# Gate and up in half banks: three products of 256 columns in place of one of 512 and one of 256

## The chip, the cores and the metric

The kernel runs on one core of a Trainium2 chip. What counts is the device time of one execution in microseconds (us), lower being better. TensorE (PE in the profile) makes the matrix products; its weight loads have rows of their own (PEld). VectorE is DVE, ScalarE is ACT, GpSimd is POOL, and SyncE (SP) issues the loads of the weights.

## What is computed

One layer of a decoder trunk over 256 tokens and 1024 channels: RMSNorm, a combined projection, three kinds of attention, a gated merge, an output projection, a residual, and then a SwiGLU feed-forward part. The change is in the first half of the last line but one:

```
h = rms_norm(x, pre_ffn_g[l])
f = (jax.nn.silu(h @ w_ffn_gate[l]) * (h @ w_ffn_up[l])) @ w_ffn_down[l]
x = x + rms_norm(f, post_ffn_g[l])
```

`w_ffn_gate` and `w_ffn_up` are 1024 x 2816, `w_ffn_down` is 2816 x 1024, all float32.

## The kernel before

**Precision.** TensorE takes operands in a rounded float32 form (fp32r). Each factor is therefore split into a high part and the rest: `xh` and `xl` for the activations, `wh` and `wl` for the weights. A product of two factors is the sum of three products: high by high, high by low, low by high. ACT makes the high part of each half unit of weights by a rounding copy (L522, `hi`), and DVE makes the low part by a subtraction (L854 and L856, `lo`).

**Feed-forward stage.** Gate and up run over 11 blocks of 256 features (`GU_BLOCKS`, `GU_W`). The first block, here block 0, is computed with tokens on partitions, the other ten (blocks 1 to 10, `i` in the code) with features on partitions: the weights are the stationary operand and the 256 tokens are the moving one. Blocks 1 and 2 are written out, and the other eight stand in a loop that has two blocks in its body. A block is two groups `c` of 128 features, and a group is two steps of 512 of the 1024 channels, so a block is four steps `s` (`features_sub`). In a step, TensorE goes through four slices of 128 channels for gate (`gu` = 0) and then four for up (`gu` = 1).

PSUM tile `acc` has two pairs of banks; a group uses pair `1 - c`, one bank of 512 columns for gate and one for up. In the kernel before, the high weights of a slice are multiplied by `xlh[:, k]`, where `xl` (256 columns) and `xh` (256 columns) lie side by side: one product of 512 columns, L1616. The low weights are then multiplied by `xh` alone, onto the second 256 columns: L1618. So when a group ends, a bank holds two halves that have still to be added.

**After a group.** ACT copies the second halves of both banks to `glu` (`second_halves`, L786). DVE adds the first halves to them (`sums_features`, L1199; semaphore `halves_done`), and multiplies gate by the tokens' norm factor `rowr` (L1201; `gate_done`). ACT applies SiLU (L791), DVE multiplies by up (`products_features`, L1206; `prod_done`), and ACT and DVE split the result into `ah` and `al` for the down product. On both engines these instructions are put between the `hi` and `lo` of coming steps by an order that is written out by hand. TensorE starts a group only when the banks that it is to write are free: from block 2 on, it waits for `halves_done` of the group before last.

**Semaphores.** `mm_done` counts steps of TensorE. `acc0_done` counts blocks, at the point where a block's first bank is complete; in the feature blocks that is after the gate part (`gu` = 0) of a block's last step. It stands at 21, which is `B_GU + 1`, when block 0 is done, and becomes 22 near the end of block 1.

Of the kernel before, what the change touches and what calls it, by code (L numbers as in the profile page):

```python
# [27 lines left out]
ALU = mybir.AluOpType  # L28
ACT = mybir.ActivationFunctionType
# [3 lines left out]
SEQ = 256  # L33
TILES = SEQ // P
D = 1024
KD = D // P
# [25 lines left out]
B_ATT, B_MEMKV, B_TAIL, B_GATE, B_MOBA, B_MEM, B_GATE_NSA, B_NSA, B_MIX, B_GU, B_DOWN = 0, 4, 5, 6, 10, 12, 14, 16, 18, 20, 31  # L62
GU_BLOCKS, GU_W = 11, 256
U_GU, U_DOWN = 32, 54
UNITS = U_DOWN + 2 * KF // 4
V_GATE, V_MOBA, V_MEM, V_GATE_NSA, V_NSA, V_MIX, V_GU, V_DOWN = 24, 40, 42, 44, 52, 56, 2 * U_GU, 2 * U_DOWN
# [87 lines left out]
def build_layer(nc, a, out, g_scratch):  # L154
# [13 lines left out]
    with ExitStack() as ctx:  # L168
# [6 lines left out]
        def sem(name):  # L175
            return ctx.enter_context(nc.semaphore(name))
# [8 lines left out]
        xlh = sb("xlh", [P, KD, 2, SEQ], F32R)  # L185
        xl, xh = xlh[:, :, 0, :], xlh[:, :, 1, :]
# [59 lines left out]
        with late:  # L246
# [3 lines left out]
            with ExitStack() as early:  # L250
                tmp = sb("tmp", [P, TILES, SLICE], F32, early)
            glu = sb("glu", [P, TILES, 2, GU_W], F32, late)
            silu, act_tok = glu[:, :, 0, :], glu[:, :, 1, :]
            rowr = sb("rowr", [P, SEQ], F32, late)
# [3 lines left out]
        acc = psum("acc", [P, 2, TILES, 512])  # L258
# [9 lines left out]
        mm_done = sem("mm_done")  # L268
        acc0_done = sem("acc0_done")
# [30 lines left out]
        silu_done, prod_done, at_done, ah_done, al_done = (sem("silu_done"), sem("prod_done"), sem("at_done"),  # L300
                                                           sem("ah_done"), sem("al_done"))
        y_done, m_done = sem("y_done"), sem("m_done")

        rowr_pe, rowr_done, gate_done = sem("rowr_pe"), sem("rowr_done"), sem("gate_done")
        copy_done, halves_done = sem("copy_done"), sem("halves_done")

        x1_done, fin_done = [sem("x1_done0"), sem("x1_done1")], [sem("fin_done0"), sem("fin_done1")]

        sq_done, sum_done, scaled = sem("sq_done"), sem("sum_done"), sem("scaled")
# [1 line left out]
        block = ctx.enter_context(nc.Block())  # L311
# [195 lines left out]
        def _(act):  # L507
# [176 lines left out]
            for n in range(JOBS + 2):  # L684
# [4 lines left out]
                if n < JOBS:  # L689
# [5 lines left out]
                    for t in range(TILES):  # L695
                        lo, hic = prob_cols(kind, t)
                        ins = nc.scalar.activation(sx[:, n % 2, lo:hic], src[:, n % 2, lo:hic], ACT.Exp,  # L697
                                                   bias=jst[:, 1, n, t:t + 1], scale=SCALE,
                                                   accum_out=jst[:, 2, n, t:t + 1])
# [78 lines left out]
                act.wait_ge(at_done, 1)  # L778
                nc.scalar.activation(ah[:, 0:2, :], ptb[:], ACT.Copy).then_inc(ah_done, 1)

            def second_halves(i, c):

                act.wait_ge(mm_done, i * 4 + (V_GU + 2 * c + 2))
                if not isinstance(i, int) or i > 1:
                    act.wait_ge(al_done, 2 * i + (c - 2))
                nc.scalar.activation(glu[:, c], acc[:, 1 - c, :, SEQ:2 * SEQ], ACT.Copy).then_inc(copy_done, 1)  # L786

            def silu_features(i, c):

                act.wait_ge(gate_done, 2 * i + (c - 1))  # L790
# [7 lines left out]
            def ffn_act(i, j, parts=None):  # L798

                for s in range(4):  # L800
                    block, c = (i - 1, 1) if s < 2 else (i, 0)
                    if s % 2 == 0:
                        second_halves(block, c)
                    if parts is None:
                        ffn_hi(i, j, s)
                    elif s < len(parts):
                        hi_to(parts[s])
                    (silu_features, ah_features)[s % 2](block, c)
# [4 lines left out]
            act.wait_ge(rowr_pe, 1)  # L813
            nc.scalar.activation(rowr[:], sbank[:, 0, 0:SEQ], ACT.Copy).then_inc(rowr_done, 1)
            ah_turned()
            second_halves(1, 0)
            hi_to(FFN_PARTS[0][2])
            silu_features(1, 0)
            hi_to(FFN_PARTS[0][3])
# [5 lines left out]
            split[0] = V_GU + 4 * (GU_BLOCKS - 2) + FFN_AHEAD  # L825
            for i in (GU_BLOCKS - 2, GU_BLOCKS - 1):
                ffn_act(i, i % 2, [split[0] + s for s in range(4)])
            second_halves(GU_BLOCKS - 1, 1)
            hi_to(V_DOWN + FFN_AHEAD)
            silu_features(GU_BLOCKS - 1, 1)  # L830
            hi_to(V_DOWN + 1 + FFN_AHEAD)
# [14 lines left out]
        def _(dve):  # L846
# [155 lines left out]
            for i in range(HPG):  # L1002
                ins = nc.vector.tensor_scalar(hidv[:, :, i, 0:NCMP],
                                              hx[:, 2, 2 * NCMP:4 * NCMP].rearrange("p (g c) -> p g c", g=GROUPS),
                                              0.5, None, ALU.mult)
# [54 lines left out]
            for n in range(JOBS + 2):  # L1060
                if n < JOBS:
                    kind, h, _q, _k, bh = jobs[n]
# [3 lines left out]
                    else:  # L1066
# [8 lines left out]
                        for t in range(TILES):  # L1075
# [3 lines left out]
                            ins = nc.vector.reduce_max(jst[:, 0, n, t:t + 1], sx[:, n % 2, c0:c1], axis=AX)  # L1079
# [113 lines left out]
                nc.vector.tensor_tensor(al[:, 0:2, :], ptb[:].rearrange("p (k n) -> p k n", k=2),  # L1193
                                        ah[:, 0:2, :].bitcast(F32), ALU.subtract).then_inc(al_done, 1)

            def sums_features(i, c):

                dve.wait_ge(copy_done, 2 * i + (c - 1))
                nc.vector.tensor_tensor(glu[:, c], acc[:, 1 - c, :, 0:SEQ], glu[:, c], ALU.add).then_inc(halves_done, 1)  # L1199
                dve.wait_ge(halves_done, 2 * i + (c - 1))  # L1200
                nc.vector.tensor_tensor(silu[:, c], silu[:, c], rowr[:], ALU.mult).then_inc(gate_done, 1)  # L1201

            def products_features(i, c):

                dve.wait_ge(silu_done, 2 * i + (c + 1))
                nc.vector.tensor_tensor(act_tok[:, c], act_tok[:, c], silu[:, c], ALU.mult).then_inc(prod_done, 1)  # L1206

            def al_features(i, c):

# [4 lines left out]
            def ffn_dve(i, j, parts=None):  # L1214

                for s in range(4):
                    block, c = (i - 1, 1) if s < 2 else (i, 0)
                    if s % 2 == 0:
                        sums_features(block, c)
                    if parts is None:  # L1220
                        ffn_lo(i, j, s)
                    elif s < len(parts):
                        lo_to(parts[s])
                    (products_features, al_features)[s % 2](block, c)
# [2 lines left out]
            lo_to(V_GU + 4 + FFN_AHEAD + 1)  # L1227
            al_turned()
            dve.wait_ge(rowr_done, 1)
            sums_features(1, 0)  # L1230
            lo_to(FFN_PARTS[0][2])
            products_features(1, 0)
            lo_to(FFN_PARTS[0][3])
# [5 lines left out]
            split[0] = V_GU + 4 * (GU_BLOCKS - 2) + FFN_AHEAD  # L1239
            for i in (GU_BLOCKS - 2, GU_BLOCKS - 1):  # L1240
                ffn_dve(i, i % 2, [split[0] + s for s in range(4)])
            sums_features(GU_BLOCKS - 1, 1)
            lo_to(V_DOWN + FFN_AHEAD)
            products_features(GU_BLOCKS - 1, 1)
            lo_to(V_DOWN + 1 + FFN_AHEAD)
# [15 lines left out]
        def _(pe):  # L1261
# [347 lines left out]
            def features_sub(v, slot, c, half):  # L1609

                pe.wait_ge(lo_done, v + 1 + IN_PIECES)
                h, l = part_of(wh, slot), part_of(wl, slot)
                for gu in range(2):
                    for kk in range(4):
                        k = 4 * half + kk
                        nc.tensor.matmul(acc[:, 1 - c, gu], h[:, kk, gu], xlh[:, k].rearrange("p h n -> p (h n)"),  # L1616
                                         start=(k == 0), stop=False)
                        ins = nc.tensor.matmul(acc[:, 1 - c, gu, SEQ:2 * SEQ], l[:, kk, gu], xh[:, k], start=False, stop=(k == KD - 1))  # L1618
                    if gu == 0 and (c, half) == (1, 1):
                        ins.then_inc(acc0_done, 1)  # L1620
                ins.then_inc(mm_done, 1)

            def ffn_body(i, j, first):
                for s in range(4):
                    if first and s == 0:
                        free_acc(B_GU + 1)
                    elif first and s == 2:
                        pe.wait_ge(prod_done, 2)
                    elif s % 2 == 0:
                        pe.wait_ge(halves_done, 2 * i + (s // 2 - 3))  # L1630
                    slot = ring(4 * i + V_GU + s) if isinstance(i, int) else s
                    features_sub(i * 4 + (V_GU + s), slot, s // 2, s % 2)
                    if first and s == 0:
                        pe.wait_ge(rstd_done, 5)
                        for t in range(TILES):
                            r = rstd[:, 3, t:t + 1]
                            ins = nc.tensor.transpose(sbank[:, 0, P * t:P * t + P],
                                                      bass.AP(r.tensor, r.offset, [r.ap[0], [0, P]]), ident)
                        ins.then_inc(rowr_pe, 1)
                    if first and s == 1:  # L1640
                        pe.wait_ge(prod_done, 2)
                        for kk in range(2):
                            for t in range(TILES):
                                ins = nc.tensor.transpose(ptb[:, 256 * kk + P * t:256 * kk + P * t + P],
                                                          act_tok[:, t, P * kk:P * kk + P], ident)
                        ins.then_inc(at_done, 1)
# [7 lines left out]
                    ffn_body(it * 2 + (3 + j), 1 - j, False)  # L1654

            for n in range(2):
                pe.wait_ge(halves_done, 2 * (GU_BLOCKS - 1) - 1 + n)
                if n == 0:
                    pe.wait_ge(al_done, 2 * (GU_BLOCKS - 1) - 1)
                for i in range(11 if n == 0 else 8):  # L1660
                    v = V_DOWN + 11 * n + i
                    if n == 0 and i == 10:
                        pe.wait_ge(al_done, 2 * (GU_BLOCKS - 1) + 1)
                    sub(v, ring(v), (B_DOWN + n) % 2, ah, al, 2 * i, SLICE, i == 0, i == 10)
# [47 lines left out]
```

## Time and profile before

| | us |
|---|---|
| median of three runs of the kernel | 416.06 (415.95 to 416.11) |
| the profiled execution, from its first to its last instruction (span) | 414.5 |
| its TensorE busy | 406.9 (98%) |
| its DVE, ACT busy | 279.5 (67%), 244.3 (59%) |
| gate and up with features on partitions, blocks 1 to 10 | 235.1 to 348.8 |

Of the profiled execution only the span is given, and not a time of its own beside it; the runs' median is 1.6 us longer than that span, and a sum made on the span is carried to the median with these 1.6 us. A row of the trace gives an instruction's start, how long it lasted, its engine, its source line and its tiles. A product of TensorE lasts longer than the distance to the start of the next one, since products are pipelined; so the pace of TensorE is read from the distances between starts, here called slots.

### The profile page before, as it was taken

The numbers are of one execution on the slowest core, as the hardware profiler recorded it, in microseconds if no ns is written. First come the engines' busy times: TensorE is split into PE (matmuls) and PEld (weight loads), VectorE is DVE, ScalarE is ACT, GpSimd is POOL, SyncE is SP. The second block draws the span as 40 slices with busy tenths as digits, with TensorE's granted clock in tenths as the row PEclk, the third lists the DMA queues.
The fourth block names the chain that finished last, engine by engine and source line by source line (L and its number), as shares of the span: only waits on it lengthen the run. The fifth ranks groups of instructions, "written<-read, shape, count | busy, mean of one in ns | idle before, by whom it ended". The sixth has DMA issues, their size and how long they took to land.

```text
span 414.5 us, 6151 instructions
## 1 busy us (share of the span) xinstructions
PE 406.9 (98%) x2192; PEld 332.8 (80%) x2192; DVE 279.5 (67%) x504; ACT 244.3 (59%) x433; POOL 33.1 (8%) x72
## 2 busy tenths in 40 slices
PE   8999999999999999999999999999999999999994
PEld 4788788877777777778888888888888888888883
DVE  3863965877766789837759766777777777545434
ACT  5663973578767757644558864665555665545422
POOL 3120020021222112210000000000000000000000
PEclk9999999999999999999999999999999999999998
DMA  8999993637445323458565358366655556666002
GB/s 288 393 338 364 378 353 108 202 101 242 165 119 188 101 103 124 172 177 291 158 189 172 108 156 285 103 203 202 202 181 168 173 189 202 202 202 201 3 0 101
DMA packets 52401, 78.83 MB, mean 190 GB/s; under 512 B 2076, under 2 KB 29256, under 8 KB 52376
## 3 DMA queue, kind: packets, MB, share of 16 engines
q1 hardware_dynamic: 50472, 73.52, 53.8%
q0 software_dynamic: 1344, 4.43, 3.4%
q10 hardware_dynamic: 560, 0.56, 0.4%
q8 instruction: 14, 0.23, 0.2%
q14 instruction: 11, 0.09, 0.1%
HBM read 77.43 MB, written 1.07 MB: 189 GB/s over the span
## 4 chain that ended last, share of the span: by engine, by line
PE 90%; DMA 7%; DVE 1%; ACT 1%; issue 0%; ACTq 0%; DVEq 0%
PE acc L1616 18%; PE acc L1265 17%; PE acc L1267 16%; PE acc L1266 16%; PE acc L1618 9%; DMA raw<-in_w_in 5%; PE ob L1508 3%; PE sbank L1457 3%; PE ptb L1471 2%; DMA gx<-in_gx 2%; PE acc L1579 1%; PE acc L1580 1%; PE acc L1585 1%; DVE wl L856 1%; PE acc L1306 1%; PE acc L1310 0%
## 5 line engine op out<-in xcount | busy, mean ns | idle before, releaser
L522 ACT ACTIVATE wh<-raw 128x1024 fp32r<-128x1024 f32 (+1 forms) x126 | 130.3, 1045 | 49.1 <-PE acc L1267 30.9
L856 DVE TENSOR_TENSOR wl<-raw,wh 128x1024 fp32r<-128x1024 f32 (+1 forms) x86 | 102.1, 1199 | 49.1 <-ACT wh L522 48.9
L1616 PE MATMUL acc<-xlh,wh 128*128 128x512 f32 x320 | 113.3, 399 | 0.0
L1618 PE MATMUL acc<-xlh,wl 128*128 128x256 f32 x320 | 89.9, 281 | 0.0
L1265 PE MATMUL acc<-wh,xlh 128*128 128x512 f32 (+1 forms) x192 | 76.4, 398 | 0.5 <-DVE wl L856 0.5
L1267 PE MATMUL acc<-wh,xlh 128*128 128x512 f32 (+1 forms) x192 | 73.6, 383 | 0.0
L1266 PE MATMUL acc<-wl,xlh 128*128 128x512 f32 (+1 forms) x192 | 73.4, 382 | 0.0
L1616 PEld LDWEIGHTS acc<-xlh,wh 128*128 128x128 f32 x320 | 60.1, 188 | 14.9
L1618 PEld LDWEIGHTS acc<-xlh,wl 128*128 128x128 f32 x320 | 60.5, 189 | 0.0
L854 DVE TENSOR_TENSOR wl<-raw,wh 128x1024 fp32r<-128x1024 f32 x40 | 48.6, 1221 | 9.2 <-ACT wh L522 9.2
L1265 PEld LDWEIGHTS acc<-wh,xlh 128*128 128x128 f32 x192 | 36.1, 188 | 10.1 <-issue 4.0
L1267 PEld LDWEIGHTS acc<-wh,xlh 128*128 128x128 f32 x192 | 36.1, 188 | 7.2
L1266 PEld LDWEIGHTS acc<-wl,xlh 128*128 128x128 f32 x192 | 36.2, 188 | 6.1
L1265 PE MATMUL acc<-wh,ah 128*128 128x512 f32 x88 | 34.2, 389 | 0.0
L1266 PE MATMUL acc<-wl,ah 128*128 128x512 f32 x88 | 34.2, 389 | 0.0
L1267 PE MATMUL acc<-wh,al 128*128 128x512 f32 x88 | 34.2, 389 | 0.0
L786 ACT ACTIVATE glu<-acc 128x512 f32<-128x512 f32 x20 | 11.9, 597 | 27.2 <-PE acc L1618 27.2
L494 POOL TENSOR_SCALAR sx<-sx,jst 128x256 f32<-128x256 f32 (+1 forms) x48 | 20.2, 434 | 94.6 <-DVE jst L1091 52.7
L1199 DVE TENSOR_TENSOR glu<-acc,glu 128x512 f32<-128x512 f32 x20 | 13.8, 691 | 16.3 <-ACT glu L786 16.3
L697 ACT ACTIVATE sx<-sx,jst 128x128 f32<-128x128 f32 (+1 forms) x40 | 17.9, 450 | 8.1 <-DVE jst L1081 8.1
L1265 PEld LDWEIGHTS acc<-wh,ah 128*128 128x128 f32 x88 | 16.5, 188 | 3.5
L1266 PEld LDWEIGHTS acc<-wl,ah 128*128 128x128 f32 x88 | 16.5, 188 | 3.4
(211 smaller groups left out, 505.9 us busy)
## 6 DMA issues: line engine op xcount, KB each, us to landing
raw<-in_w_in SPq DMA_DIRECT2D x18, 1024.0 KB
raw<-in_w_ffn_gate SPq DMA_DIRECT2D x22, 512.0 KB
raw<-in_w_ffn_up SPq DMA_DIRECT2D x22, 512.0 KB
raw<-in_w_ffn_down SPq DMA_DIRECT2D x22, 512.0 KB
raw<-in_w_mix_out SPq DMA_DIRECT2D x4, 1024.0 KB
raw<-in_w_mem_kv SPq DMA_DIRECT2D x2, 1024.0 KB
raw<-in_w_nsa_o SPq DMA_DIRECT2D x2, 1024.0 KB
raw<-in_w_in SPq DMA_DIRECT2D x3, 512.0 KB, 7.2
```

The lines of the kernel that those rows point to most:

```text
L494: ins = nc.gpsimd.tensor_scalar(sx[:, n % 2, lo:hi], sx[:, n % 2, lo:hi], jst[:, 4, n, t:t + 1], 1.0, ALU.mult, ALU.mult)
L522: nc.scalar.activation(dst, src if features else src[:, :, 0:w], ACT.Copy).then_inc(hi_done, 1)
L697: ins = nc.scalar.activation(sx[:, n % 2, lo:hic], src[:, n % 2, lo:hic], ACT.Exp, bias=jst[:, 1, n, t:t + 1], scale=SCALE, accum_out=jst[ ...
L854: nc.vector.tensor_tensor(part_of(wl, k), src, part_of(wh, k).bitcast(F32), ALU.subtract).then_inc(lo_done, 1)
L856: nc.vector.tensor_tensor(wl[:, k, :, 0:w], src[:, :, 0:w], wh[:, k, :, 0:w].bitcast(F32), ALU.subtract).then_inc(lo_done, 1)
L1199: nc.vector.tensor_tensor(glu[:, c], acc[:, 1 - c, :, 0:SEQ], glu[:, c], ALU.add).then_inc(halves_done, 1)
L1265: nc.tensor.matmul(bank[:, 0:w], h[:, k, c], wh[:, slot, s, 0:w], start=first, stop=False)
L1266: nc.tensor.matmul(bank[:, 0:w], h[:, k, c], wl[:, slot, s, 0:w], start=False, stop=False)
L1267: return nc.tensor.matmul(bank[:, 0:w], l[:, k, c], wh[:, slot, s, 0:w], start=False, stop=last)
L1457: ins = nc.tensor.matmul(sbank[:, side, c0:c1], qt[half_rows(side), q, P * t:P * t + P], kt[half_rows(side), k, 0:c1 - c0], start=True, st ...
L1616: nc.tensor.matmul(acc[:, 1 - c, gu], h[:, kk, gu], xlh[:, k].rearrange("p h n -> p (h n)"), start=(k == 0), stop=False)
L1618: ins = nc.tensor.matmul(acc[:, 1 - c, gu, SEQ:2 * SEQ], l[:, kk, gu], xh[:, k], start=False, stop=(k == KD - 1))
```

## The change

The 512-column product is taken apart. Each slice now makes three products of 256 columns, and all three accumulate in the first 256 columns of the bank, so that nothing has to be added later. ACT's copy and DVE's addition go, with their semaphores. DVE's gate multiplication now reads PSUM directly, and so does its product with up. With that the banks are free only after this product, and TensorE waits for `prod_done` in place of `halves_done`. The diff, without the lines that only delete semaphores and calls of `second_halves`:

```diff
-            def second_halves(i, c):
-                act.wait_ge(mm_done, i * 4 + (V_GU + 2 * c + 2))
-                if not isinstance(i, int) or i > 1:
-                    act.wait_ge(al_done, 2 * i + (c - 2))
-                nc.scalar.activation(glu[:, c], acc[:, 1 - c, :, SEQ:2 * SEQ], ACT.Copy).then_inc(copy_done, 1)
...
-            def sums_features(i, c):
-                dve.wait_ge(copy_done, 2 * i + (c - 1))
-                nc.vector.tensor_tensor(glu[:, c], acc[:, 1 - c, :, 0:SEQ], glu[:, c], ALU.add).then_inc(halves_done, 1)
-                dve.wait_ge(halves_done, 2 * i + (c - 1))
-                nc.vector.tensor_tensor(silu[:, c], silu[:, c], rowr[:], ALU.mult).then_inc(gate_done, 1)
+            def gate_features(i, c):
+                if c == 0:
+                    dve.wait_ge(acc0_done, B_GU + 2)
+                dve.wait_ge(mm_done, i * 4 + (V_GU + 2 * c + 2))
+                if not isinstance(i, int) or (i, c) != (1, 0):
+                    dve.wait_ge(prod_done, 2 * i + c - 1)
+                if not isinstance(i, int) or i > 1:
+                    dve.wait_ge(ah_done, 2 * i + (c - 2))
+                nc.vector.tensor_tensor(silu[:, c], acc[:, 1 - c, 0, 0:SEQ], rowr[:], ALU.mult).then_inc(gate_done, 1)
 
             def products_features(i, c):
                 dve.wait_ge(silu_done, 2 * i + (c + 1))
-                nc.vector.tensor_tensor(act_tok[:, c], act_tok[:, c], silu[:, c], ALU.mult).then_inc(prod_done, 1)
+                nc.vector.tensor_tensor(act_tok[:, c], acc[:, 1 - c, 1, 0:SEQ], silu[:, c], ALU.mult).then_inc(prod_done, 1)
...
                 for gu in range(2):
                     for kk in range(4):
                         k = 4 * half + kk
-                        nc.tensor.matmul(acc[:, 1 - c, gu], h[:, kk, gu], xlh[:, k].rearrange("p h n -> p (h n)"),
-                                         start=(k == 0), stop=False)
-                        ins = nc.tensor.matmul(acc[:, 1 - c, gu, SEQ:2 * SEQ], l[:, kk, gu], xh[:, k], start=False, stop=(k == KD - 1))
+                        bank = acc[:, 1 - c, gu, 0:SEQ]
+                        nc.tensor.matmul(bank, h[:, kk, gu], xh[:, k], start=(k == 0), stop=False)
+                        nc.tensor.matmul(bank, h[:, kk, gu], xl[:, k], start=False, stop=False)
+                        ins = nc.tensor.matmul(bank, l[:, kk, gu], xh[:, k], start=False, stop=(k == KD - 1))
...
                     elif s % 2 == 0:
-                        pe.wait_ge(halves_done, 2 * i + (s // 2 - 3))
+                        pe.wait_ge(prod_done, 2 * i + (s // 2 - 1))
...
             for n in range(2):
-                pe.wait_ge(halves_done, 2 * (GU_BLOCKS - 1) - 1 + n)
+                pe.wait_ge(prod_done, 2 * (GU_BLOCKS - 1) + 1 + n)
```

The calls of `sums_features` become calls of `gate_features` at the same places. Two places of the program show what moved.

TensorE, where block 1 ends and block 2 begins, before (each row is one instruction with its line, its tiles and its output; the semaphores that it waits for stand in brackets):

```order
L1616 MATMUL acc<-xlh,wh 128x512
L1618 MATMUL acc<-xlh,wl 128x256
L1616 MATMUL acc<-xlh,wh 128x512 [waits lo_done,halves_done]
L1618 MATMUL acc<-xlh,wl 128x256
L1616 MATMUL acc<-xlh,wh 128x512
```

The same place with the change:

```order
L1608 MATMUL acc<-xlh,wh 128x256
L1609 MATMUL acc<-xlh,wh 128x256
L1610 MATMUL acc<-xlh,wl 128x256
L1608 MATMUL acc<-xlh,wh 128x256 [waits lo_done,prod_done]
L1609 MATMUL acc<-xlh,wh 128x256
L1610 MATMUL acc<-xlh,wl 128x256
```

Each pair of 512 and 256 columns has become three of 256, and the first product of block 2 waits for DVE's product in place of its sum.

DVE, from the low part of block 0's result (L1193) to the first group of block 1 (its semaphore `copy_done` is ACT's copy, `hi_done` ACT's rounding), before:

```order
L1193 TENSOR_TENSOR al<-ptb,ah 128x512 [waits ah_done]
L1199 TENSOR_TENSOR glu<-acc,glu 128x512 [waits copy_done,rowr_done]
L1201 TENSOR_TENSOR glu<-glu,rowr 128x256 [waits halves_done]
L854 TENSOR_TENSOR wl<-raw,wh 128x1024 [waits hi_done] x3
L1206 TENSOR_TENSOR glu<-glu 128x256 [waits silu_done]
L854 TENSOR_TENSOR wl<-raw,wh 128x1024 [waits hi_done]
```

The same place with the change, where L1192 is `gate_features` and L1197 the product:

```order
L1180 TENSOR_TENSOR al<-ptb,ah 128x512 [waits ah_done]
L1192 TENSOR_TENSOR glu<-acc,rowr 128x256 [waits mm_done,acc0_done,rowr_done]
L841 TENSOR_TENSOR wl<-raw,wh 128x1024 [waits hi_done] x3
L1197 TENSOR_TENSOR glu<-acc,glu 128x256 [waits silu_done]
L841 TENSOR_TENSOR wl<-raw,wh 128x1024 [waits hi_done]
```

The addition is gone, the gate multiplication reads `acc`, and it has got a wait for `acc0_done`; the three low parts and the product stand behind it as before.

## Rows read from the trace of the kernel before

**Rows 1.** The page: busy time by engine (us, share of span, instructions).

```profile
PE 406.9 (98%) x2192; PEld 332.8 (80%) x2192; DVE 279.5 (67%) x504; ACT 244.3 (59%) x433; POOL 33.1 (8%) x72
```

**Rows 2.** The chain that ended last, by line.

```profile
PE acc L1616 18%; PE acc L1265 17%; PE acc L1267 16%; PE acc L1266 16%; PE acc L1618 9%; DMA raw<-in_w_in 5%; PE ob L1508 3%; PE sbank L1457 3%; PE ptb L1471 2%; DMA gx<-in_gx 2%; PE acc L1579 1%; PE acc L1580 1%; PE acc L1585 1%; DVE wl L856 1%; PE acc L1306 1%; PE acc L1310 0%
```

**Rows 3.** Busy time by stretch, then granted clock; blocks 2 to 10, and the end.

```profile
core 0: us, PE busy (x) PEld busy (x) DVE busy (x) ACT busy (x) POOL busy (x), PEclk, DMA share, GB/s
...
247.00:348.00 101.00, 101.00 (x574) 87.57 (x573) 73.67 (x109) 58.34 (x89) 0.00 (x0) 1.00 0.60 188
...
408.00:411.00 3.00, 0.81 (x4) 0.35 (x2) 1.31 (x4) 1.07 (x3) 0.00 (x0) 1.00 0.47 175
411.00:414.40 3.40, 0.00 (x0) 0.00 (x0) 1.00 (x2) 0.00 (x0) 0.00 (x0) 0.69 0.41 154
```

**Rows 4.** Groups by line and shape: count, busy us, mean ns, idle before.

```profile
L1616 PE MATMUL acc<-xlh,wh 128*128 128x512 f32 x320 | 113.3, 399 | 0.0
L1618 PE MATMUL acc<-xlh,wl 128*128 128x256 f32 x320 | 89.9, 281 | 0.0
...
L1265 PE MATMUL acc<-wh,ah 128*128 128x512 f32 x88 | 34.2, 389 | 0.0
```

**Rows 5.** Timeline of PE, end of gate and up: ten pairs, then the first down products.

```profile
344.91 0.40 PE L1616 MATMUL acc<-xlh,wh 128*128 128x512 f32 x1
...
348.44 0.40 PE L1616 MATMUL acc<-xlh,wh 128*128 128x512 f32 x1
348.68 0.28 PE L1618 MATMUL acc<-xlh,wl 128*128 128x256 f32 x1
348.80 0.40 PE L1265 MATMUL acc<-wh,ah 128*128 128x512 f32 x1
349.04 0.39 PE L1266 MATMUL acc<-wl,ah 128*128 128x512 f32 x1
```

**Rows 6.** Timeline of PE in the down product, first and last of 17 products.

```profile
352.21 0.39 PE L1265 MATMUL acc<-wh,ah 128*128 128x512 f32 x1
...
355.84 0.39 PE L1266 MATMUL acc<-wl,ah 128*128 128x512 f32 x1
```

**Rows 7.** Timeline of PE in the projection's 280-column tail, first and last of 22.

```profile
68.52 0.29 PE L1267 MATMUL acc<-wh,xlh 128*128 128x280 f32 x1
...
71.20 0.29 PE L1267 MATMUL acc<-wh,xlh 128*128 128x280 f32 x1
```

**Rows 8.** Four transposes (128 columns) in block 1 and the product behind them.

```profile
240.95 0.60 PE L1644 MATMUL ptb<-const,glu 128*128 128x128 f32 x4
...
241.31 0.48 PE L1616 MATMUL acc<-xlh,wh 128*128 128x512 f32 x1
...
L1644 PE MATMUL ptb<-const,glu x4: 272/272/273, 241.0 to 241.3; 128*128 128x128 f32 x4
```

**Rows 9.** Timeline of DVE, first group of block 1.

```profile
243.54 0.42 DVE L1201 TENSOR_TENSOR glu<-glu,rowr 128x256 f32<-128x256 f32 x1
243.89 3.49 DVE L854 TENSOR_TENSOR wl<-raw,wh 128x1024 fp32r<-128x1024 f32 x3
247.30 0.42 DVE L1206 TENSOR_TENSOR glu<-glu 128x256 f32<-128x256 f32 x1
```

**Rows 10.** Timeline of PE: last gate product of block 1, first product of block 2.

```profile
245.50 0.28 PE L1618 MATMUL acc<-xlh,wl 128*128 128x256 f32 x1
...
247.04 0.40 PE L1616 MATMUL acc<-xlh,wh 128*128 128x512 f32 x1
```

**Rows 11.** The page's groups that the change removes, and DVE's product in block 0.

```profile
L786 ACT ACTIVATE glu<-acc 128x512 f32<-128x512 f32 x20 | 11.9, 597 | 27.2 <-PE acc L1618 27.2
L1199 DVE TENSOR_TENSOR glu<-acc,glu 128x512 f32<-128x512 f32 x20 | 13.8, 691 | 16.3 <-ACT glu L786 16.3
...
L1187 DVE TENSOR_TENSOR glu<-acc,glu x2: 412/418/424, 237.9 to 238.2; 128x256 f32<-128x256 f32 x2
```

**Rows 12.** Timeline of ACT and DVE in the loop, after one group.

```profile
264.29 0.60 ACT L786 ACTIVATE glu<-acc 128x512 f32<-128x512 f32 x1 [1.55 <-PE acc L1618]
...
267.12 0.42 DVE L1206 TENSOR_TENSOR glu<-glu 128x256 f32<-128x256 f32 x1
```

More of the change, by code:

```diff
@@ L304, in build_layer @@
         rowr_pe, rowr_done, gate_done = sem("rowr_pe"), sem("rowr_done"), sem("gate_done")
-        copy_done, halves_done = sem("copy_done"), sem("halves_done")
         x1_done, fin_done = [sem("x1_done0"), sem("x1_done1")], [sem("fin_done0"), sem("fin_done1")]
@@ L801, in ffn_act @@
                     block, c = (i - 1, 1) if s < 2 else (i, 0)
-                    if s % 2 == 0:
-                        second_halves(block, c)
                     if parts is None:
@@ L815, in _ @@
             ah_turned()
-            second_halves(1, 0)
             hi_to(FFN_PARTS[0][2])
@@ L827, in _ @@
                 ffn_act(i, i % 2, [split[0] + s for s in range(4)])
-            second_halves(GU_BLOCKS - 1, 1)
             hi_to(V_DOWN + FFN_AHEAD)
@@ L1218, in ffn_dve @@
                     if s % 2 == 0:
-                        sums_features(block, c)
+                        gate_features(block, c)
                     if parts is None:
@@ L1229, in _ @@
             dve.wait_ge(rowr_done, 1)
-            sums_features(1, 0)
+            gate_features(1, 0)
             lo_to(FFN_PARTS[0][2])
@@ L1241, in _ @@
                 ffn_dve(i, i % 2, [split[0] + s for s in range(4)])
-            sums_features(GU_BLOCKS - 1, 1)
+            gate_features(GU_BLOCKS - 1, 1)
             lo_to(V_DOWN + FFN_AHEAD)
```

## Prediction

> **What bounds the kernel now.** I began with busy time by engine: TensorE is busy 98% of the span, DVE 67%, ACT 59% [rows 1]. A busy TensorE need not be at its peak, so I went on to the chain that ended last: it consists of TensorE products, and L1616 and L1618, the two that the change replaces, hold 18% and 9% of it [rows 2]. The view by stretches shows the stage itself: from 247 to 348 us TensorE has no idle time, at the full clock (granted share 1.00, the 2.4 GHz level), while DVE is busy 73.7 of 101 us and ACT 58.3 [rows 3]. So in this stage time is TensorE's slots, and what DVE and ACT lose or gain is worth nothing unless a wait reaches TensorE. Last I read the slots in the timeline of PE, since the mean duration (399 and 281 ns, [rows 4]) counts overlap.
>
> **Slots.** Ten pairs of L1616 and L1618 take from 344.91 to 348.44, so a pair costs 3.53 / 10 = 0.353 us [rows 5]. Seventeen products of 512 columns in the down stage start within 3.63 us, 16 slots of 0.2269 us [rows 6]. Twenty-two products of 280 columns in the projection's tail start within 2.68 us, 21 slots of 0.1276 us [rows 7]. Each of these products has a weight load of its own, also where two in succession use the same weights.
>
> **What the change does to TensorE.** A pair had 768 columns in two products; now it is 768 columns in three. 320 pairs become 960 products of 256 columns, so the term is 320 x (3 x s - 0.353), where s is the slot of a 256-column product that follows another. The trace has no such run, so I bound s.
>
> From below, if nothing but columns and a fixed addition counts: 512 columns are 0.2133 us at 2.4 GHz and take 0.2269, an addition of 0.0136; 280 columns are 0.1167 and take 0.1276, an addition of 0.0109. For 256 columns (0.1067) that gives 0.1176 to 0.1203, three of them 0.353 to 0.361: a term of 0 to +2.5 us.
>
> From above, if the weight load behind a product of 256 columns isn't hidden in full: the pair's own 256-column slot is 0.353 - 0.2269 = 0.126, and the 280-column slot, the nearest run of equal short products, is 0.1276. Three of them are 0.378 to 0.383: +8.1 to +9.6 us.
>
> I take the upper case, for three reasons in rows. A 512-column product that follows a 256-column one lasts 0.40 us, while in the down stage it lasts 0.389 [rows 4, 5]. That isn't due to the operands of gate and up: the first product of the down stage, with quite other operands, stands behind the last 256-column product, lasts 0.40 and has a slot of 0.24, and the next one is back at 0.39 [rows 5]. And the 9 to 10 ns are about what 256 columns are shorter than 280 (24 columns, 10 ns). So a product of 256 columns seems to be some 10 ns too short to cover the load for the one behind it; now every product of the stage stands behind such a one, where only half did. I take s = 0.127, between the two rows: 3 x 0.127 = 0.381, and 320 x 0.028 = **+9.0 us**.
>
> The Trainium skill ("TensorE: Matmul & The Clock Gate", section "LDWEIGHTS (loading the stationary operand)") gives a load of 128 columns 128 / 1.2 = 107 ns, and in "Back-to-back issue gap" says that in a stream of loads and products both set the spacing; the rows above agree that the load isn't free, at 0.126 us. The same section's table has 262 cycles for 256 columns, an estimate of 0.109 us at 2.4 GHz; by it the term would be 320 x (0.327 - 0.353) = -8.3 us.
>
> **The new wait in block 1.** The gate multiplication of group 0 now has to wait until `acc0_done` is 22. That count is reached only by the gate part of block 1's *last* step, so for i = 1 this waits for the second group of block 1, three half steps later than needed; from block 2 on the count is long there. Behind it on DVE stand three low parts and the product (L1197), and for that product TensorE now waits before block 2. Let E be the time at which TensorE is done with block 1. Before, the last gate product of block 1 started at 245.50, lasted 0.28, and block 2 began at 247.04 [rows 10]. With slots of 0.127 there are 12 up products behind it, so it ends at E - 13 x 0.127 + 0.28 = E - 1.37, and DVE begins some 0.05 later. From the start of L1201 to the start of L1206 DVE needed 247.30 - 243.54 = 3.76 us, the three low parts (3.49) included [rows 9]; the gate multiplication now reads PSUM, where a 256-column one of block 0 takes 0.418, as long as from SBUF [rows 9, 11]. So the product starts at E + 2.44 and ends at E + 2.86, and the first product of block 2 also has its weight load uncovered, 0.09 us by the 0.48 that a product lasts behind the transposes, against 0.39 [rows 6, 8]. **+3.0 us**, once. From below this wait would be nothing only if DVE didn't stand in that order; from above the price is the same with slower slots, since E moves with them. Before, this stood well: L1206 began at 247.30 and TensorE needed only the sum L1199.
>
> **What costs nothing.** ACT's copies (20 of 597 ns) and DVE's sums (20 of 691 ns) go [rows 11]; both engines have room in the stage, so 25.7 us of work are worth nothing, since TensorE waited for neither. The later release of the banks is also hidden, except in block 1: in the loop, a group's copy starts at 264.29 and its product ends at 267.54, 3.3 us after the group [rows 12]; without the copy and the sum it ends about 2.6 us after, and TensorE comes back to the bank only after the other group, 16 pairs or 5.6 us later, 6.1 with the new slots. If that cover were gone, each of 19 groups would cost what is missing. SP, the queues and the DMAs are not touched; they only get more time.
>
> **Sum.** On the span 414.5 + 9.0 + 3.0 = 426.5; with the 1.6 us by which the runs stand above the span, 428.1 against a median of 416.06. A difference of 0.2%, 0.8 us, is about what a measurement of this kernel can tell from none.
>
> **Rivals.**
> *The load is hidden after all*: slots of 0.1176 to 0.1203, and only the wait is left. For it speaks that the start of a 512-column product is stamped 0.12 after the 256-column one [rows 5], against it that it then lasts longer. Time: 416.06 + 3.0 + (0 to 2.5) = 418.9 to 421.5.
> *Faster*: a slot of 0.109, the distance of the four transposes, each with a load of 128 columns ((0.60 - 0.272) / 3, [rows 8]). They stream fewer columns, and the product behind them waits for its load, which speaks against it. Place: all 960 products; the term is 320 x (0.327 - 0.353) = -8.3, with the wait -5.3, so 410.8. It decides from s = (0.353 - 3.0 / 320) / 3 = 0.1145 on; slower slots than that lose. That is the table of the Trainium skill cited above ("Back-to-back issue gap"); the 512-column rows, 0.2269 against its 518 cycles, contradict it by 5%.
> *The wait isn't there*, because the count comes earlier than I read it or DVE gets to the product sooner: 425.1 with the slots as forecast.
> *The clock falls in the wait*: at the end of the program TensorE's granted share is 1.00 from 408 to 411, where it still worked for 0.81 us, and 0.69 from 411 to 414.4, where it didn't work at all [rows 3]. A wait of 3 us in mid-kernel could bring it to the 1.2 GHz level; were it there for as long as the wait, half of 3 us would be lost: 429.6.
>
> **How the numbers follow.** The forecast, both terms as worked out, 0.66: 428.1, its own range 426.5 to 429.0. With the clock's fall 0.08 (429.6). Without the wait 0.03 (425.1). Load hidden 0.17 (418.9 to 421.5). Slots near 0.1145, no change, 0.02. Faster 0.04 (410.8). The range reaches from 420.0, which takes in a third of the hidden-load case, to 430.5: some 0.82. Faster by over 0.2%: 0.04; within: 0.02; slower: 0.94.
>
> **What would show it.** In the timeline of PE after, distances of 0.127 between L1608, L1609 and L1610, about 121.9 us for the 960 and not 113; one idle time of TensorE of some 3 us before block 2's first L1608, with DVE's L1197 as its releaser, and DVE idle before the first L1192 until TensorE's L1610; no other wait of TensorE in the stage; ACT and DVE with 10 to 14 us less work each. Slots of 0.12 or less would make the first term wrong, a block 2 without idle time the second.

## Result and the profile after

The change made the kernel slower: a median of 423.04 us (421.89 to 423.84, four runs) against 416.09, a ratio of 1.0158 with a 95% interval of 1.0137 to 1.0178. The profiled execution took 423.14 us, with a span of 421.4 against 414.5 before: 6.9 us more. These 6.9 us lie in three places.

Busy time by engine on the page after, beside [rows 1]:

```profile
PE 410.6 (97%) x2512; PEld 351.2 (83%) x2512; DVE 267.2 (63%) x484; ACT 232.3 (55%) x413; POOL 33.1 (8%) x72
```

TensorE has 320 products and 320 weight loads more. DVE has 12.3 us less work and ACT 12.0, and that bought nothing.

**Slots.** The timeline of PE after, in the middle of the loop, from the first product of a triple to the first product eight triples later, beside [rows 5]:

```profile
299.85 0.28 PE L1608 MATMUL acc<-xlh,wh 128*128 128x256 f32 x1
299.97 0.28 PE L1609 MATMUL acc<-xlh,wh 128*128 128x256 f32 x1
300.09 0.28 PE L1610 MATMUL acc<-xlh,wl 128*128 128x256 f32 x1
...
302.73 0.28 PE L1608 MATMUL acc<-xlh,wh 128*128 128x256 f32 x1
```

Eight triples (three products of 256 columns each) take 2.88 us: 0.360 each, 0.120 a slot. Against 0.353 for a pair that is 320 x 0.007 = 2.2 us. The columns alone would be 0.1067 at 2.4 GHz, so each product adds 0.0133, much as a 512-column product does (0.0136, [rows 6]). The table of the Trainium skill ("TensorE: Matmul & The Clock Gate", section "Back-to-back issue gap") has 262 cycles for 256 columns, for a product taken by itself, an estimate of 0.109 us at 2.4 GHz; here, with a load for each product, it is 10% more.

**Wait.** The timeline of PE after, around the start of block 2, beside [rows 10]:

```profile
247.23 0.28 PE L1610 MATMUL acc<-xlh,wl 128*128 128x256 f32 x1
250.38 0.46 PE L1608 MATMUL acc<-xlh,wh 128*128 128x256 f32 x1 [2.87 <-DVE glu L1197]
...
251.07 0.42 PE L1608 MATMUL acc<-xlh,wh 128*128 128x256 f32 x1
...
253.63 0.41 PE L1608 MATMUL acc<-xlh,wh 128*128 128x256 f32 x1
253.84 0.34 PE L1609 MATMUL acc<-xlh,wh 128*128 128x256 f32 x1
254.02 0.28 PE L1610 MATMUL acc<-xlh,wl 128*128 128x256 f32 x1
254.14 0.28 PE L1608 MATMUL acc<-xlh,wh 128*128 128x256 f32 x1
```

Without a wait block 2 would begin at 247.35; it begins at 250.38, 3.0 us later, released by DVE's L1197.

**Lower clock.** From there the distances are 2.56 / 12 = 0.213 up to 253.63, which is 256 columns at 1.2 GHz, and 0.12 again from 254.02 on. The 17 products from 250.38 to 254.02 take 3.64 us where 17 x 0.120 = 2.04 would do: 1.6 us more. The view by stretches says why (PE's busy time, and behind the five engines the granted clock), beside [rows 3]:

```profile
235.00:247.00 12.00, 12.00 (x102) 11.96 (x101) 4.25 (x7) 7.27 (x11) 0.00 (x0) 1.00 0.55 177
247.00:254.00 7.00, 4.13 (x22) 3.92 (x21) 6.59 (x9) 2.77 (x5) 0.00 (x0) 0.76 0.49 154
...
247.60:250.30 2.70, 0.00 (x0) 0.00 (x0) 2.70 (x5) 0.39 (x1) 0.00 (x0) 1.00 0.06 9
250.60:253.90 3.30, 3.30 (x17) 3.30 (x17) 2.99 (x5) 1.54 (x3) 0.00 (x0) 0.50 0.94 302
...
254.00:260.00 6.00, 6.00 (x52) 6.00 (x51) 2.60 (x5) 2.20 (x4) 0.00 (x0) 1.00 0.70 224
```

TensorE idles after 247.5. While it does nothing (247.6 to 250.3) the granted share is still 1.00; from 250.6 to 253.9, when it works again, it is 0.50, the level of 1.2 GHz; then it is 1.00 again. So the price falls on the products behind the wait. The Trainium skill, same page (Part 1, "The HAM clock gate"), says that TensorE is throttled by default and activity releases it; the trace agrees in the order, a fall behind 2.9 us without work and a rise while it works. Not every execution has the fall: over its whole length the one of 421.89 us had a granted share of 0.999, and the other three, all a microsecond or more longer, 0.992 to 0.995.

The sum for the profiled execution is 2.2 + 3.0 + 1.6 = 6.8 of 6.9 us.

Where the wait comes from is seen on DVE after, beside [rows 9]:

```profile
246.16 0.42 DVE L1192 TENSOR_TENSOR glu<-acc,rowr 128x256 f32<-128x256 f32 x1 [3.05 <-PE acc L1610]
246.50 3.48 DVE L841 TENSOR_TENSOR wl<-raw,wh 128x1024 fp32r<-128x1024 f32 x3
249.91 0.42 DVE L1197 TENSOR_TENSOR glu<-acc,glu 128x256 f32<-128x256 f32 x1
```

DVE sits idle for 3.05 us until TensorE's L1610 has raised `acc0_done`, then makes three low parts, and only then the product for which TensorE waits.

### The profile page after: what moved, and what is told of

It reads as the page before. It is cut to its first block, busy times and chain, and to the rows that moved or that the text cites. A ratio compares the mean times of both kernels' runs of the same rounds, so it can differ in the third digit from the quotient of the medians.

```text
span 421.4 us, 6750 instructions
## 1 busy us (share of the span) xinstructions
PE 410.6 (97%) x2512; PEld 351.2 (83%) x2512; DVE 267.2 (63%) x484; ACT 232.3 (55%) x413; POOL 33.1 (8%) x72
## 4 chain that ended last, share of the span: by engine, by line
PE 89%; DMA 7%; DVE 2%; ACT 1%; issue 0%; ACTq 0%; DVEq 0%
PE acc L1256 16%; PE acc L1258 16%; PE acc L1257 16%; PE acc L1608 9%; PE acc L1609 9%; PE acc L1610 9%; DMA raw<-in_w_in 5%; PE ob L1499 3%; PE sbank L1448 3%; PE ptb L1462 2%; DMA gx<-in_gx 2%; PE acc L1570 1%; PE acc L1571 1%; PE acc L1576 1%; DVE wl L841 1%; DVE wl L843 1%
## 5 line engine op out<-in xcount | busy, mean ns | idle before, releaser
L1608 PE MATMUL acc<-xlh,wh 128*128 128x256 f32 x320 | 91.5, 286 | 2.9 <-DVE glu L1197 2.9
L1609 PE MATMUL acc<-xlh,wh 128*128 128x256 f32 x320 | 91.3, 285 | 0.0
L1610 PE MATMUL acc<-xlh,wl 128*128 128x256 f32 x320 | 91.2, 285 | 0.0
L1608 PEld LDWEIGHTS acc<-xlh,wh 128*128 128x128 f32 x320 | 62.1, 194 | 3.1 <-DVE glu L1197 3.1
L1609 PEld LDWEIGHTS acc<-xlh,wh 128*128 128x128 f32 x320 | 62.2, 194 | 0.0
L1610 PEld LDWEIGHTS acc<-xlh,wl 128*128 128x128 f32 x320 | 62.2, 194 | 0.0
```

Source lines behind the costliest of these rows:

```text
L1608: nc.tensor.matmul(bank, h[:, kk, gu], xh[:, k], start=(k == 0), stop=False)
L1609: nc.tensor.matmul(bank, h[:, kk, gu], xl[:, k], start=False, stop=False)
L1610: ins = nc.tensor.matmul(bank, l[:, kk, gu], xh[:, k], start=False, stop=(k == KD - 1))
```

## The experiments

The theory after the result had three terms: slots, wait, lower clock. e1, e2, e3 and e5 take them apart; the others ask why the pair of before took 0.353, since the prediction had drawn the wrong conclusion from that. Medians of the kernel before beside them were 416.3 (e1 to e4), 416.3 (e6 to e9), 416.4 (e5, e10, e11) and 416.25 (e12).

### e1: without the wait for `acc0_done`

```diff
-                if c == 0:
-                    dve.wait_ge(acc0_done, B_GU + 2)
```

> The changed kernel without the wait for acc0_done in gate_features. Theory: the changed kernel pays three things: slots (three of 0.120 us in place of a pair of 0.353, +2.1 us), the wait before block 2 (+3.0) and the lower clock behind it (about +1.6 in the profiled run). Here only the first is left: 416.1 + 2.1 = 418.2 us, no idle time of TensorE over 0.2 us before block 2, granted clock 1.00 there. Rival: the later release of the banks (after the product, not after the sum) costs something in every block: then the time stays above 419 and TensorE shows short waits for prod_done in all blocks.

Measured: 418.5 us, ratio 1.0056 (1.0041 to 1.0070). TensorE has no wait in gate and up. The stretch 247 to 254 is full, and in the timeline of PE four triples take 1.44 us across the start of block 2:

```profile
247.00:254.00 7.00, 7.00 (x61) 7.00 (x60) 5.70 (x10) 3.24 (x5) 0.00 (x0) 1.00 0.90 290
...
246.76 0.28 PE L1606 MATMUL acc<-xlh,wh 128*128 128x256 f32 x1
...
248.20 0.28 PE L1606 MATMUL acc<-xlh,wh 128*128 128x256 f32 x1
```

Slots are 0.120. So what is left, 2.2 us, is the slots; the wait and what follows from it cost 4.5 of 6.9, and the later release of the banks costs nothing, as forecast.

### e2: the product ahead of the three low parts

```diff
             gate_features(1, 0)
-            lo_to(FFN_PARTS[0][2])
             products_features(1, 0)
+            lo_to(FFN_PARTS[0][2])
```

> The changed kernel with the wait for acc0_done kept, but with DVE's first product of block 1 ahead of the three low parts. Theory: of the 3.0 us wait, 2.8 are the three low parts that stand between the late gate multiplication and the product; with the product ahead of them TensorE waits some 0.3 us, the clock does not fall, and the time is 418.4 to 418.8. Rival: the low parts then come too late for TensorE, which waits as long in the next step (low part ready at 248.7, needed at 250.5 by the trace of the changed kernel), and the time stays near 421 to 423.

Measured: 419.8 us, ratio 1.0088 (1.0070 to 1.0107). Block 2 begins at 247.44, 0.2 late. But TensorE then waits once more, before the second group of block 2. Timelines of PE, then of DVE:

```profile
247.44 0.38 PE L1608 MATMUL acc<-xlh,wh 128*128 128x256 f32 x1
...
254.11 0.39 PE L1608 MATMUL acc<-xlh,wh 128*128 128x256 f32 x1 [0.67 <-DVE glu L1197]
...
247.30 4.62 DVE L841 TENSOR_TENSOR wl<-raw,wh 128x1024 fp32r<-128x1024 f32 x4
...
253.64 0.41 DVE L1197 TENSOR_TENSOR glu<-acc,glu 128x256 f32<-128x256 f32 x1
```

That is neither what I expected nor the rival: it isn't the low parts that are late but the next product (253.64 to 254.05), since DVE now has four low parts in succession before it. The clock stayed at 1.00. So the order of DVE's work made the wait 3.0 us long; the late `acc0_done` remains and, with the low parts in their new place, costs 1.3 us more than e1.

### e3: TensorE kept busy in the wait

```diff
+                        if isinstance(i, int) and (i, s) == (2, 0):
+                            for f in range(22):
+                                nc.tensor.matmul(ob[:, 0:SEQ], xh[:, f % KD, 0:P], xh[:, f % KD], start=True, stop=True)
                         pe.wait_ge(prod_done, 2 * i + (s // 2 - 1))
```

> The changed kernel with 22 products of 256 columns into an unused bank (their result is not used) while TensorE waits before block 2: 22 x 0.120 = 2.6 us of the 3.0. Theory: the wait itself stays, the clock does not fall, and only the third term goes: 421.3 us with little spread (the changed kernel had 421.9 to 423.8), granted clock 1.00 after the wait. Rival: the products behind the wait are slow for another reason (weights or DVE), then distances of 0.21 us stay there and the time is about 423.

Measured: 421.7 us (421.57 to 422.19), ratio 1.0136 (1.0119 to 1.0152), against 421.89 to 423.84 of the changed kernel. Timeline of PE:

```profile
247.26 2.80 PE L1624 MATMUL ob<-xlh 128*128 128x256 f32 x22
250.30 0.39 PE L1608 MATMUL acc<-xlh,wh 128*128 128x256 f32 x1 [0.23 <-DVE glu L1197]
250.52 0.28 PE L1609 MATMUL acc<-xlh,wh 128*128 128x256 f32 x1
250.64 0.28 PE L1610 MATMUL acc<-xlh,wl 128*128 128x256 f32 x1
```

Block 2 begins as late as in the changed kernel (250.30), but its products follow at 0.12 at once, and the clock is 1.00 from 247 to 254. So the slow products behind the wait come of TensorE's idleness, and cost 1.3 us by the medians. The one execution of the changed kernel with hardly a fall, 421.89, lies among those of e3.

### e5: the old products with the new wait

```diff
+                if c == 0:
+                    dve.wait_ge(acc0_done, B_GU + 2)
                 dve.wait_ge(copy_done, 2 * i + (c - 1))
...
-                        pe.wait_ge(halves_done, 2 * i + (s // 2 - 3))
+                        pe.wait_ge(prod_done, 2 * i + (s // 2 - 1))
```

> The kernel before, with its pairs of 512 and 256 columns, ACT's copy and DVE's sum, but with the new waits: DVE's sum of group 0 for acc0_done, TensorE for prod_done in place of halves_done. Theory: the wait does not depend on the slots; the sum begins at 245.8, the product 4.5 us later (247.30 - 242.83 before), so TensorE waits 3.7 us instead of 3.0, and the clock falls behind it in most executions (0 to 2 us): 420.0 to 421.9. Rival: the wait in the changed kernel comes of slower steps that make DVE late; then the old products show no wait, and the time is 416.3.

Measured: 420.35 us (419.71 to 422.58), ratio 1.0111 (1.0082 to 1.0141). TensorE waits 3.62 us, so the wait doesn't depend on the products. The granted share is 0.50 here already from 249.6 on, before TensorE comes back, and up to 256.3. The surprise is in the pair's pace, before and long after the wait (timeline of PE, and the view by stretches between):

```profile
242.00 0.40 PE L1618 MATMUL acc<-xlh,wh 128*128 128x512 f32 x1
...
245.53 0.40 PE L1618 MATMUL acc<-xlh,wh 128*128 128x512 f32 x1
...
249.60:250.40 0.80, 0.00 (x0) 0.00 (x0) 0.80 (x2) 0.00 (x0) 0.00 (x0) 0.50 0.00 0
250.50:256.30 5.80, 5.57 (x17) 4.79 (x18) 4.15 (x7) 2.27 (x4) 0.00 (x0) 0.50 0.97 319
...
250.73 0.79 PE L1618 MATMUL acc<-xlh,wh 128*128 128x512 f32 x1 [3.62 <-DVE glu L1208]
...
299.88 0.39 PE L1618 MATMUL acc<-xlh,wh 128*128 128x512 f32 x1
300.11 0.27 PE L1620 MATMUL acc<-xlh,wl 128*128 128x256 f32 x1
300.22 0.40 PE L1618 MATMUL acc<-xlh,wh 128*128 128x512 f32 x1
...
303.34 0.39 PE L1618 MATMUL acc<-xlh,wh 128*128 128x512 f32 x1
```

Ten pairs take 3.53 us before it (0.353 each) and 3.46 after it (0.346). The same instructions in one execution have two paces. The time lies in the range that I expected, but partly by luck, since the faster pace wasn't in that sum: over the pairs behind the wait it gives back nearly 2 us, which by difference leaves some 2 for the lower clock (an estimate).

### e10 and e11: what changes the pair's pace

The kernel before with one edit each: in e10 TensorE waits for `prod_done`, in e11 it makes one more product.

```diff
-                        pe.wait_ge(halves_done, 2 * i + (s // 2 - 3))
+                        pe.wait_ge(prod_done, 2 * i + (s // 2 - 1))
```

```diff
                         pe.wait_ge(halves_done, 2 * i + (s // 2 - 3))
+                        if isinstance(i, int) and (i, s) == (2, 0):
+                            nc.tensor.matmul(ob[:, 0:100], xh[:, 0, 0:P], xh[:, 0, 0:100], start=True, stop=True)
```

> The kernel before with one edit: TensorE waits for prod_done in place of halves_done (no wait for acc0_done). By the trace of before the product of block 1 ends at 247.7 and TensorE needs it at 247.04, so it idles some 0.8 us there, too short for the clock to fall. In the run with the old products and the new wait the pair of 512 and 256 columns took 0.353 us before the wait and 0.347 behind it. Theory: any break in the stream of products can change the pair's pace, and the pair behind this one takes 0.347: 416.3 + 0.8 - 2.0 = 415.1. Rival: only the fall of the clock and its return change the pace: 0.353 stays, 417.1.

> The kernel before with one more product of 100 columns into an unused bank before block 2 (its result is not used), so that the stream shifts by an odd amount without idle time. Theory: the pace of the pair depends on how the products stand to something that runs beside them, and a shift may change it: 0.347 a pair and 414.3, or no change if the shift meets the same state. Rival: the pace changes only with an idle TensorE: 0.353 and 416.4.

Measured: e10 415.17 us, ratio 0.9971 (0.9961 to 0.9982), with an idle time of 0.57 us; e11 414.64 us, ratio 0.9959 (0.9946 to 0.9973). Timeline of PE in e10 and then in e11:

```profile
247.58 0.49 PE L1616 MATMUL acc<-xlh,wh 128*128 128x512 f32 x1 [0.57 <-DVE glu L1206]
...
299.69 0.39 PE L1616 MATMUL acc<-xlh,wh 128*128 128x512 f32 x1
...
303.16 0.39 PE L1616 MATMUL acc<-xlh,wh 128*128 128x512 f32 x1
```

```profile
247.00 0.21 PE L1632 MATMUL ob<-xlh 128*128 128x100 f32 x1
...
299.82 0.39 PE L1616 MATMUL acc<-xlh,wh 128*128 128x512 f32 x1
300.05 0.27 PE L1618 MATMUL acc<-xlh,wl 128*128 128x256 f32 x1
300.16 0.40 PE L1616 MATMUL acc<-xlh,wh 128*128 128x512 f32 x1
...
303.98 0.39 PE L1616 MATMUL acc<-xlh,wh 128*128 128x512 f32 x1
```

In e10 ten pairs take 3.47 us, in e11 twelve take 4.16, 0.3467 each, and so up to the end of the stage. The 288 pairs of blocks 2 to 10 make 1.9 us at 0.0066 less a pair, about what e11 gained. With one product more, whose result nobody uses, the kernel is 1.8 us faster than before: the best version here. Neither idleness nor the clock is needed for it, so e10's rival and e11's rival both fall.

### e4, e9, e7, e8: the order and the operands of the pair

In e4 the four products of 512 columns of a gate or up part stand first, then its four of 256; in e9 all eight of a step.

```diff
                         nc.tensor.matmul(acc[:, 1 - c, gu], h[:, kk, gu], xlh[:, k].rearrange("p h n -> p (h n)"),
                                          start=(k == 0), stop=False)
+                    for kk in range(4):
+                        k = 4 * half + kk
                         ins = nc.tensor.matmul(acc[:, 1 - c, gu, SEQ:2 * SEQ], l[:, kk, gu], xh[:, k], start=False, stop=(k == KD - 1))
```

> The kernel before, with the four products of 512 columns of a gate or up part first and then its four of 256, in place of alternating. Theory: the 6 ns by which a pair (0.3533) is longer than 0.2269 + 0.120 belong to each step from a 256-column to a 512-column product; 80 of 320 such steps are left, so 240 x 6.4 ns = 1.5 us are gained: 414.5 us. Rival, the reason given in the prediction (the load behind a 256-column product is not hidden): four 256-column slots of 0.126 in succession, no gain, 416.1. Second rival: the 6 ns belong to the 512-column product with its operands in this stage: 416.1 too, with 512-column slots of 0.233 next to each other.

> The kernel before, with all eight products of 512 columns of a step first (gate and up), then the eight of 256. Theory: what the grouped kernel gained came from fewer changes between widths, and half of the remaining ones go: 40 fewer changes each way of at most 9 ns, 415.0 to 415.3. Rival: the gain came from the products of one kind standing together and is exhausted: 415.3.

Measured: e4 415.28 us, ratio 0.9979 (0.9970 to 0.9987); e9 415.08 us, ratio 0.9974 (0.9963 to 0.9986). Timeline of PE in e4:

```profile
300.19 1.09 PE L1616 MATMUL acc<-xlh,wh 128*128 128x512 f32 x4
301.11 0.64 PE L1620 MATMUL acc<-xlh,wl 128*128 128x256 f32 x4
301.58 1.09 PE L1616 MATMUL acc<-xlh,wh 128*128 128x512 f32 x4
...
302.99 1.09 PE L1616 MATMUL acc<-xlh,wh 128*128 128x512 f32 x4
```

Eight pairs take 2.80 us, 0.350 each; the 256-column products have (0.64 - 0.28) / 3 = 0.12 among themselves (0.118 by their starts in the trace), not the 0.126 of the prediction. Of 1.5 us expected 1.0 came, and the 512-column products have 0.232 on average among themselves, where no 256-column product stands ahead and the down stage has 0.227 [rows 6]. Two single runs of e4's order, with one operand of the 512-column products replaced (gate and up aren't computed then), ask whether an operand is the cause. Of their edits only the replaced operand is shown, first in e7:

```diff
-nc.tensor.matmul(acc[:, 1 - c, gu], h[:, kk, gu], xlh[:, k].rearrange("p h n -> p (h n)"),
+nc.tensor.matmul(acc[:, 1 - c, gu], h[:, kk, gu], wh[:, slot, kk % 2],
```

and, in e8:

```diff
-nc.tensor.matmul(acc[:, 1 - c, gu], h[:, kk, gu], xlh[:, k].rearrange("p h n -> p (h n)"),
+nc.tensor.matmul(acc[:, 1 - c, gu], xh[:, k, 0:P], xlh[:, k].rearrange("p h n -> p (h n)"),
```

> The grouped kernel with another moving operand in the 512-column products: 512 columns of wh in place of xl and xh, so that gate and up are not computed. It measures one distance: 512-column products that follow each other take 0.231 us in the grouped kernel and 0.227 in the down stage. If the moving operand (xl beside xh) causes the 4 ns, they fall to 0.227 here; if the stationary one does (slices of wh), they stay at 0.231.

> The grouped kernel with another stationary operand in the 512-column products: 128 columns of xh in place of a slice of wh, so that gate and up are not computed. The counterpart of the run with another moving operand: if the stationary operand causes the 4 ns, the distances fall from 0.231 to 0.227 us; if the moving one does, they stay.

Measured: 415.02 and 415.12 us, one execution each. Timeline of PE, e7 and then e8:

```profile
299.94 1.09 PE L1616 MATMUL acc<-wh 128*128 128x512 f32 x4
```

```profile
300.03 1.08 PE L1616 MATMUL acc<-xlh 128*128 128x512 f32 x4
```

The 512-column products keep the distance of 0.232 on average in both, and their mean duration of 393 ns. So neither operand by itself is the cause of these 0.232. What these four kernels gain can't be told from what a shift of the stream gives by itself (e11); they don't decide anything on order.

### e6 and e12: have three products of 256 columns another pace?

e6 is e1 with the products of a kind in succession, e12 is e1 with the product of 100 columns.

```diff
+                    for part, (w, x) in enumerate(((h, xh), (h, xl), (l, xh))):
+                        for kk in range(4):
+                            k = 4 * half + kk
+                            ins = nc.tensor.matmul(bank, w[:, kk, gu], x[:, k], start=(k == 0 and part == 0),
+                                                   stop=(k == KD - 1 and part == 2))
```

> The changed kernel without the wait for acc0_done, with the three kinds of products of a gate or up part in succession (four of high weights by xh, four of high weights by xl, four of low weights by xh). Question: why is the slot 0.120 us here and 0.118 among the four 256-column products that follow each other in the grouped kernel? Theory: alternating operands cost 2 ns each time; then slots become 0.118, and 960 x 2 ns = 1.9 us are gained: 416.6. Rival: the slot of a product with these columns is 0.118 to 0.120 whatever the order, and the time stays at 418.5.

> The changed kernel without the wait for acc0_done, with one more product of 100 columns into an unused bank before block 2 (its result is not used). The same addition brought the kernel before from 0.353 to 0.347 us a pair. Question: have three products of 256 columns a second pace too? Theory: no, they take 0.120 each in every run so far, also behind the wait and the clock's fall: 418.5 + 0.1 = 418.6. Rival: they have, 0.118 or less, as the run of four in the grouped kernel: 416.7 or less.

Measured: e6 418.53 us, ratio 1.0055 (1.0040 to 1.0070); e12 418.74 us, ratio 1.0057 (1.0043 to 1.0071). Timeline of PE, e6 and then e12:

```profile
300.59 1.12 PE L1607 MATMUL acc<-xlh,wh 128*128 128x256 f32 x8
301.55 0.64 PE L1607 MATMUL acc<-xlh,wl 128*128 128x256 f32 x4
302.03 1.12 PE L1607 MATMUL acc<-xlh,wh 128*128 128x256 f32 x8
```

```profile
299.91 0.28 PE L1606 MATMUL acc<-xlh,wh 128*128 128x256 f32 x1
...
302.43 0.28 PE L1606 MATMUL acc<-xlh,wh 128*128 128x256 f32 x1
```

Twelve products in 1.44 us, and seven triples in 2.52 us: 0.120 a slot in both, so e6's rival and e12's theory hold. In every trace here these triples have 0.120 at the full clock, also behind an odd product, so no better pace of the changed kernel has shown.

## Why the prediction was right, and where it was wrong

**Right: TensorE's slots bound the stage.** Some 24 us less work on DVE and ACT gained nothing, and the later release of the banks showed no wait in e1.

**Right: the new wait, its place and its size.** Forecast 3.0, measured 3.0, with the releaser named. e1 shows that the one line makes it, e2 that three low parts ahead of the product make it long, e5 that the old products have it too.

**Wrong: the slot term.** The step that failed is "From above, if the weight load behind a product of 256 columns isn't hidden in full", and the choice of s = 0.127 after it. The term measured 2.2 us, not 9.0, and the prediction's own sign against it, "Slots of 0.12 or less", came. The true slot, 0.120, stood in the prediction as the bound from below (0.1176 to 0.1203), with a chance of 0.17. A fixed addition of some 0.013 us to the columns was the right rule for 512 and 256, and the pair's faster pace is just the sum of the two: 0.2269 + 0.120 = 0.3469 against 0.3467. The reasons came down to one observation: a 512-column product that lasts 0.40 and a pair that is 6.6 ns longer than that sum. But the pair loses these 6.6 ns behind an odd product (e11) with the same loads, operands and order, so a 256-column product isn't too short by itself to cover the load behind it, and the 0.126 didn't show that the load isn't free. I had read a property of the instructions out of a single pace, and no run bears out the agreement with 24 columns, 10 ns. Even the 2.2 us hold only against the slower pace: against 0.3467 the same triples would cost 320 x (0.360 - 0.3467) = 4.3 us, an estimate.

**The clock's fall was the rival with 0.08, and it came.** Its price, half of 3 us, was right: it cost 1.6 us in the profiled execution and 1.3 by the medians of the changed kernel and e3. The fall lay behind the wait and not in it.

**That the range held the time was luck.** The forecast of 428.1 is 5 us too high, and the time lies outside the forecast's own range of 426.5 to 429.0. What came is the hidden load together with the clock's fall, 416.1 + 2.2 + 3.0 + 1.6 = 422.9, a combination that wasn't among the cases. The whole range reached down to 420.0 to take in a part of the hidden-load case, and it would have held that case without the fall too (421.3).

**Left open.** What gives the pair its two paces: the operands, the loads and the order are the same in both, and neither the clock nor idleness is needed (e11). Of the 67 executions of the kernel before that stood beside the experiments, six took 414.1 to 414.5 us and the others 416.1 to 416.7, with none between; that is the difference of 2.1 us that two paces make over 320 pairs (320 x 0.0066), but no trace of such an execution was taken, so that is not shown. What a count of `acc0_done` was to guard in the changed kernel I can't tell either; e1 has only `mm_done` there.

## What to carry to other kernels

Where TensorE is the bound, the number of products counts beside the columns: here each of 256 or 512 columns cost its columns at 2.4 GHz and 0.013 us more, so that cutting a wide product in two costs here, whatever it saves on DVE and ACT. Look in a diff for a wait whose count comes later than its data, and then at what stands behind it in the order of its engine; a single such place cost twice what 320 cut products did. And don't build a mechanism on some nanoseconds of one trace's pace before another trace, shifted a little, shows them too.

## What the runs showed of the hardware that I had not expected

A periodic stream of products of 512 and 256 columns showed two paces, 0.353 and 0.3467 us a pair, with the clock at 1.00 in both; behind one product of 100 columns, or behind 0.57 us of idle time, it kept the faster one for the remaining 100 us of the stage. The triples of 256 columns had 0.120 in all runs. And behind an idle time of 2.9 us in mid-kernel TensorE worked at its lower level, with slots of 0.213, though the granted share had still been 1.00 while it idled (in e5 it had fallen before the idle time ended); behind idle times of 0.57 (e10) and 0.67 us (e2) its slots were those of the full clock.
